# Attention logits and their row maximum in one VectorE instruction a head

## What was changed

The factor 64 ** -0.5 is multiplied once into the weights of the B and C query norms. Logits are then score plus bias, one `tensor_tensor_reduce` a head and part (local keys, cached keys), which also takes a running maximum: it starts at the sink logit for B or at -3e38, and the part of the cached keys continues from that of the local keys. Where there is nothing to add, a zero column is spread over the row. The separate `tensor_reduce` is gone; a drain stands between the two parts, and `lg_read` is counted by the last of the new instructions. The reciprocal is taken of two numbers, and a copy spreads them over 64 columns.

```diff
+        def nothing(l, n):
+            return par[:, l, C_ZERO:C_ZERO + 1].to_broadcast([P, n])
...
             if x["t"] == 0:
-                ins = nc.vector.tensor_scalar(lg[:, :, 0:nl], sc, L ** -0.5, None, ALU.mult)
+                bias = [nothing(l, nl)] * 2
             elif x["kind"] == "B":
                 m0 = (x["loc"][0] - x["t"] + 1) * P
-                nc.vector.scalar_tensor_tensor(lg[:, :, 0:nl], sc, L ** -0.5,
-                                               swamask[:, m0:m0 + nl].unsqueeze(1).to_broadcast([P, 2, nl]), ALU.mult, ALU.add)
+                bias = [swamask[:, m0:m0 + nl]] * 2
             else:
...
-                nc.vector.scalar_tensor_tensor(lg[:, :, 0:nl], sc, L ** -0.5, bias, ALU.mult, ALU.add)
+                bias = [rpb[:, h, m0:m0 + 8, :].rearrange("p m c -> p (m c)") for h in x["heads"]]
+            local = att[:, 16 + 2 * (i % 2):18 + 2 * (i % 2)]
+            top = local if x["ctx"] else att[:, a:a + 2]
+            for p in range(2):
+                floor = par[:, l, C_SINK + x["heads"][p]:C_SINK + x["heads"][p] + 1] if x["kind"] == "B" else -3e38
+                ins = nc.vector.tensor_tensor_reduce(lg[:, p, 0:nl], sc[:, p], bias[p], 1.0, floor, ALU.add, ALU.max,
+                                                     top[:, p:p + 1])
...
-            if x["ctx"]:
-                ins = nc.vector.tensor_scalar(lg[:, :, nl:n], ps[:, 1024:2048].rearrange("p (u c) -> p u c", u=2)[:, :, 0:PAST],
-                                              L ** -0.5, None, ALU.mult)
-            ins.then_inc(S["lg_read"], 1)
-            w = n
...
-                w = n + 1
-            dve.drain()
-            nc.vector.tensor_reduce(att[:, a:a + 2], lg[:, :, 0:w], AX.X, ALU.max)
-            dve.drain()
+            dve.drain()
+            if x["ctx"]:
+                for p in range(2):
+                    ins = nc.vector.tensor_tensor_reduce(lg[:, p, nl:n], bank(2 + p)[:, 0:PAST], nothing(l, PAST), 1.0,
+                                                         local[:, p:p + 1], ALU.add, ALU.max, att[:, a + p:a + p + 1])
+                dve.drain()
+            ins.then_inc(S["lg_read"], 1)
...
-                    nc.vector.reciprocal(att_rec(i - 1),
-                                         att[:, a:a + 2].unsqueeze(2).to_broadcast([P, 2, L])).then_inc(S["r_ready"], 1)
+                    nc.vector.reciprocal(att[:, a + 12:a + 14], att[:, a:a + 2])
+                    dve.drain()
+                    nc.vector.tensor_copy(att_rec(i - 1),
+                                          att[:, a + 12:a + 14].unsqueeze(2).to_broadcast([P, 2, L])).then_inc(S["r_ready"], 1)
...
+            for c in (C_SQN, C_NQN):
+                nc.vector.tensor_scalar(par[:, :, c:c + 1], par[:, :, c:c + 1], L ** -0.5, None, ALU.mult)
```

More of the change, by code:

```diff
@@ L100, in build @@
         cols = sb("cols", [P, 32])
-        att = sb("att", [P, 16])
+        att = sb("att", [P, 24])
         rt = sb("rt", [P, KT, NE])
@@ L1554, in logits_dve @@
             if x["t"] == 0:
-                ins = nc.vector.tensor_scalar(lg[:, :, 0:nl], sc, L ** -0.5, None, ALU.mult)
+                bias = [nothing(l, nl)] * 2
             elif x["kind"] == "B":
                 m0 = (x["loc"][0] - x["t"] + 1) * P
-                nc.vector.scalar_tensor_tensor(lg[:, :, 0:nl], sc, L ** -0.5,
-                                               swamask[:, m0:m0 + nl].unsqueeze(1).to_broadcast([P, 2, nl]), ALU.mult, ALU.add)
-            else:
-                m0, h = 7 - 2 * (x["t"] - 1), x["heads"][0]
-                bias = rpb[:, h:h + 2, m0:m0 + 8, :].rearrange("p h m c -> p h (m c)")
-                nc.vector.scalar_tensor_tensor(lg[:, :, 0:nl], sc, L ** -0.5, bias, ALU.mult, ALU.add)
+                bias = [swamask[:, m0:m0 + nl]] * 2
+            else:
+                m0 = 7 - 2 * (x["t"] - 1)
+                bias = [rpb[:, h, m0:m0 + 8, :].rearrange("p m c -> p (m c)") for h in x["heads"]]
[5 more added lines that the diff above has]
+                                                     top[:, p:p + 1])
             if l == 0 and i in LATE_AT:
                 nc.vector.tensor_copy(mrow(0, LATE_AT[i]), bank(2)[:, 256:512]).then_inc(S["mod_row"], 1)
-            if x["ctx"]:
-                ins = nc.vector.tensor_scalar(lg[:, :, nl:n], ps[:, 1024:2048].rearrange("p (u c) -> p u c", u=2)[:, :, 0:PAST],
-                                              L ** -0.5, None, ALU.mult)
-            ins.then_inc(S["lg_read"], 1)
-            w = n
             if x["kind"] == "B":
```

## The computation

```python
# B, latent block i: 3 blocks of local keys, 256 cached keys, one sink logit
l_loc = jnp.where(mask, jnp.einsum('bkgqd,bksd->bkgqs', qi, ki).astype(jnp.float32) * scale, NEG_INF)
...
# C, latent row r: 8 rows of 64 local keys with a bias, 256 cached keys
l_loc = jnp.einsum('bhqd,bhrkd->bhqrk', qr, kr).astype(jnp.float32) * scale + bias[None]
l_loc = jnp.where(col_mask[:, None, :], l_loc, NEG_INF).reshape(b, h, GRID_W, nloc)
l_ctx = jnp.einsum('bhqd,bhpd->bhqp', qr, ck).astype(jnp.float32) * scale
p = jax.nn.softmax(jnp.concatenate([l_loc, l_ctx], axis=-1), axis=-1).astype(v.dtype)
```

## Where the time went without the edit

| what | value |
| --- | --- |
| time, median of 3 runs | 2448.89 us (2447.66 to 2449.43) |
| span of the profiled execution | 2445.5 us |
| busy: PE, DVE, ACT | 89%, 65%, 45% |
| chain that ended last: PE, DVE, ACT | 76%, 13%, 5% |
| attention of layer 1, from the first scores | about 1597 to 1689 us |
| row maximum (L1576), C pairs of latent tiles | 16 of 1.75 us |
| reciprocal (L1591) | 40 of 0.95 us |
| steady attention, 1617 to 1674 us: PE, DVE, ACT busy | 54.0, 54.7, 40.8 of 57 us |

### Profiler output for the unedited kernel

The page is one execution under the profiler, slowest core; times in us unless marked ns, Lnnn a source line. Parts: engine busy times, 40 slices in busy tenths (PEclk is TensorE's granted clock), DMA queues, the critical chain, the costliest instruction groups (busy, mean ns, idle before and its releaser), DMA issues.

```text
span 2445.5 us, 52023 instructions
## 1 busy us (share of the span) xinstructions
PE 2182.3 (89%) x22734; PEld 1372.9 (56%) x22734; DVE 1592.7 (65%) x2501; ACT 1094.5 (45%) x1400; POOL 84.2 (3%) x94
## 2 busy tenths in 40 slices
PE   2999988777989999998999988887879999999894
PEld 1566678755545555554566678755554454444442
DVE  3656545577355454456746545586469999988796
ACT  3333412346142222213333422365347878877683
POOL 0000000000000000000000000000000111100001
PEclk7999979889989999999999979888869999999897
DMA  8210010052143435121211010010069999998895
GB/s 311 78 56 34 8 39 4 32 226 92 70 172 121 173 146 233 53 87 35 78 53 36 1 46 4 19 55 1 1 278 403 406 406 406 405 403 347 331 372 213
DMA packets 58290, 381.23 MB, mean 156 GB/s; under 512 B 7280, under 2 KB 8432, under 8 KB 16592
## 3 DMA queue, kind: packets, MB, share of 16 engines
q1 hardware_dynamic: 46704, 321.01, 33.4%
q0 software_dynamic: 11360, 56.89, 6.0%
HBM read 362.41 MB, written 15.47 MB: 155 GB/s over the span
## 4 chain that ended last, share of the span: by engine, by line
PE 76%; DVE 13%; ACT 5%; DVEq 2%; DMA 2%; issue 1%; SPq 1%; ACTq 0%; POOL 0%; PEldq 0%
PE ps L147 11%; PE ps L148 11%; PE ps L149 11%; PE ps L1983 7%; PE ps L1957 5%; PE ps L1959 5%; PE ps L1958 5%; PE ps L320 2%; PE ps L1259 2%; PE ps L1255 2%; PE ps L1243 1%; DVE att L1576 1%; PE ps L1512 1%; PE ps L1265 1%; DVE work L260 1%
## 5 line engine op out<-in xcount | busy, mean ns | idle before, releaser
L147 PE MATMUL ps<-scan,work 128*128 128x512 f16 (+1 forms) x1024 | 286.6, 304 | 40.1 <-DVE work L260 32.8
L148 PE MATMUL ps<-scan,work 128*128 128x512 f16 (+1 forms) x1024 | 287.7, 304 | 0.0
L149 PE MATMUL ps<-scan,work 128*128 128x512 f16 (+1 forms) x1024 | 284.3, 303 | 0.0
L1941 DVE SCALAR_TENSOR_TENSOR work<-ring,work 128x2048 f16<-128x2048 f32 x68 | 154.1, 2287 | 21.3 <-ACT work L1937 21.3
L1664 DVE SCALAR_TENSOR_TENSOR xT<-ps,mod,xT 128x128 f32<-128x128 f32 x208 | 102.3, 544 | 96.0 <-PE ps L149 96.0
L147 PEld LDWEIGHTS ps<-scan,work 128*128 128x128 f16 x1024 | 100.8, 98 | 112.3 <-issue 32.2
L147 PE MATMUL ps<-pj,scan 128*128 128x128 f16 (+1 forms) x544 | 152.2, 304 | 10.4 <-DVE pj L495 7.4
L1941 DVE SCALAR_TENSOR_TENSOR scan<-ring,scan 128x2048 f16<-128x2048 f32 x68 | 155.5, 2288 | 8.4 <-ACT scan L1937 8.4
L1941 DVE SCALAR_TENSOR_TENSOR pj<-hT,pj 128x2048 f16<-128x2048 f32 x68 | 152.5, 2284 | 6.3 <-ACT pj L1937 6.3
L148 PE MATMUL ps<-pj,scan 128*128 128x128 f16 (+1 forms) x544 | 154.9, 304 | 0.0
L260 DVE SCALAR_TENSOR_TENSOR work<-ring,work 128x2048 f16<-128x2048 f32 x52 | 118.5, 2288 | 55.8 <-ACT work L253 55.3
(11 more groups left out here) (416 smaller groups left out, 5081.4 us busy)
## 6 DMA issues: line engine op xcount, KB each, us to landing
ring<-in_e SPq DMA_DIRECT2D x136, 1024.0 KB, 8.4
hT<-in_e SPq DMA_DIRECT2D x68, 1024.0 KB, 8.0
ring<-in_d SPq DMA_DIRECT2D x33, 1024.0 KB, 6.5
ring<-in_wmod SPq DMA_DIRECT2D x24, 1024.0 KB, 9.3
ring<-in_win SPq DMA_DIRECT2D x24, 1024.0 KB, 4.9
pj<-in_wmod POOLq DMA_DIRECT2D x12, 1024.0 KB, 7.0
hT<-in_wmod POOLq DMA_DIRECT2D x12, 1024.0 KB, 15.9
yslots<-pj POOLq DMA_DIRECT2D x17, 512.0 KB, 8.6
```

What stands on the lines that cost most here:

```text
L147: nc.tensor.matmul(out, w[0], x[0], start=start, stop=False)
L148: nc.tensor.matmul(out, w[0], x[1], start=False, stop=False)
L149: return nc.tensor.matmul(out, w[1], x[0], start=False, stop=stop)
L1941: nc.vector.scalar_tensor_tensor(msplit(n)[1], mring(n), W_SCALE, msplit(n)[0], ALU.mult, ALU.subtract).then_inc(S["m_used"], 1)
```

## On the chip

The edit hardly moved the run time (+0.3%).

| | median, us | lowest to highest | executions | ratio to before, 95% interval |
| --- | --- | --- | --- | --- |
| before | 2448.7 | 2445.6 to 2450.5 | 20 | |
| after | 2456.3 | 2448.9 to 2462.9 | 20 | 1.003 [1.0022, 1.0038] |

A forecast was written before the change was run, and what follows sets the result against it. A TensorE-VectorE loop through one set of score banks bounds attention. Over 32 full pairs, plus 2 to 7 us with accumulator reads, less about 1.2 us a layer, leaves plus 2 us: 2451 us, range 2441 to 2465.

The forecast's parts named there:

- slower held a little less likely than no change: Whole kernel: chance of slower 0.35, within 0.2% 0.38, faster 0.27.
- VectorE and TensorE form a loop through one set of banks: Attention: next scores wait for VectorE's last read, its logits for TensorE's transposes of an older pair; 4.57 us where bare.
- The new instruction at the elementwise rate, with a read of the accumulator: Attention logits: 0.68 us for 512 columns; each maximum may need a read, four adding 0.3 to 0.4 us.
- the forecast's estimate of 2.15 us without reads: A C pair's two local and two cached instructions after the change, at the elementwise rate: about 2.15 us.
- The forecast's 4.85 us for the second C pair: Attention before the change: the second C pair's period, 4.85 us, against 4.57 at best afterwards.
- The sum, plus 2 us: Attention, both layers: release, accumulator reads and the last pair's shorter chain nearly cancel, leaving plus 2 us.
- plus 2 to 7 us for the later release: 32 full attention pairs: plus 2 to 7 us with accumulator reads, minus 4 us without.
- the shorter chain of the last pair: End of each layer's attention: the last pair's shorter chain gives back about 1.2 us a layer.
- The strongest way to faster, gaps of TensorE that close: Attention: accumulator hidden and early maximum closes TensorE's gaps, 0.3 us a pair, 2440 us; faster overall 0.27.
- The half-rate reduction that the forecast feared: Attention logits: a reduction at half the elementwise rate would cost over 1 us a pair, about 2490 us.

## Looking back

### Why the prediction was right, and what it left out

The forecast was 2451 us, between 2441 and 2465, with slower held a little less likely than no change; 2456.3 us was measured, 0.3% slower. That the number came out within 5 us is partly luck: most of the loss has a cause for which the forecast had no term.

The main cause of the loss is not in the code that was changed. The change frees 52 us of VectorE and gains nothing in sum, because it also lets go of the score banks later: over both layers the scores move apart by 3.9 us in all (5.6 where one pair met the lower clock), which spends the 4.3 us gained behind the last scores. Attention is 1.2 us longer in one profile and 0.3 us shorter in another (197.4 us before). The 7.6 us come mostly from TensorE's granted clock in the delta-rule scans, the stages ahead of each layer's attention, whose code is the same: 189.6 and 188.6 us at a mean clock of 0.84 and 0.85 in the longest execution, 186.2 and 187.1 us in another, against 185.6 and 183.4 us at 0.87 and 0.88 before.

- *VectorE and TensorE form a loop through one set of banks: right.* The forecast said that VectorE's saving would become waiting, since the next scores wait for its last read and its logits wait for TensorE's transposes. The idle time of the scores for VectorE grew from 4.6 to 10.6 us, and VectorE itself waits over 1 us a pair for transposes. With the banks of the local scores released as soon as they are read, the changed kernel is 10.4 us faster, and attention falls from 197.1 or 198.7 to 188.2 us. With the old, slow reciprocal put back behind the new logits, attention does not grow (196.1 us), so that saving was idle time.
- *The new instruction at the elementwise rate, with a read of the accumulator: right in kind, too dear in size.* The forecast priced the read at 0.1 us each, from ScalarE. It measured 0.08 us, about half of it hidden if the forecast's estimate of 2.15 us without reads is right: a C pair's four instructions take 2.32 us, not 2.45 to 2.55. Steady periods in layer 1 came out at 4.6 to 4.85 us, where 4.6 to 4.9 were forecast; behind a group of modulation matmuls a C pair took 5.13 us. The forecast's 4.85 us for the second C pair of the kernel before is that of the first such pair in layer 1; the next two took 4.72 us.
- *The sum, plus 2 us: right for attention, with a term left out for the rest.* For the attention stages it holds (between minus 0.3 and plus 1.2 us), by two terms: plus 2 to 7 us for the later release, where 3.9 to 5.6 were measured, and minus 2.4 us for the shorter chain of the last pair in two layers, where minus 4.3 were measured. It took the rest of the program as given, and that is the step that failed. In the longest execution the scans alone are 9.3 us longer; in another, which is 4.4 us above the profile before, they are 4.3 us longer. For the median the size is an estimate: the mean granted clock over whole executions was 0.931 in 90 of the kernel before and 0.928 in 20 of the changed one, which is 15 us more at the lower level, and one such us goes with 0.26 to 0.32 us of time from execution to execution of one kernel and with 0.38 us between the two profiles' scans. That makes 4 to 6 us of the 7.6.
- *Where that term comes from: shown in part.* Two VectorE instructions, 0.24 us together, whose result nothing reads, put at the start of the kernel before, give 2455.1 us; between the two scans they give 2451.9, behind both 2448.3, as before. The folded factor alone, which is two such instructions, gives 2451.5 us with attention unchanged. The factor as an operand of the new instruction, with no instruction added ahead of the first scan, gives 2452.0 in place of 2455.4 us. So two added instructions ahead of the scans can cost 3 to 7 us, by the clock, though nothing reads their result; they are about half of the change's loss, and the other half has no shown origin. Why something so small does it stays open: moved to where VectorE waits, the two instructions still cost as much; a scan was long in one profile although nothing ahead of it differed; and with the early release and no fold, 108 more VectorE instructions ahead of layer 1's scan left it as it was (183.7 us).
- *The strongest way to faster, gaps of TensorE that close: it exists, and needed another edit.* The short reciprocal alone closes them in the kernel before (17.96 us a tile of four pairs against about 18.5, and 18.8 with the change) and gives 2440.5 us, 0.9977 [0.9966, 0.9988]. The change with the local banks released early and without the folded instructions gives 2437.3 us, 0.9954 [0.9941, 0.9966], with attention at 187.8 us and the scans as before. The half-rate reduction that the forecast feared did not occur.

### What to carry to other kernels

Before fusing work into an instruction that reads a buffer, ask when that buffer is given back: moving a reduction ahead of the release puts it on the loop through the producer, and the saved engine time turns into waiting; release each bank when it is read. An effect of a few tenths of a per cent should be looked for stage by stage, also where nothing was edited, and compared with a control that adds harmless instructions; here such a control moved the time by 7 us at the start of the kernel, by 3 us between the scans and by nothing behind them. A reciprocal of a broadcast operand is best taken of the few numbers and copied: 0.4 in place of 0.95 us, and 5 us of attention in the kernel before.

### What the runs showed of the hardware

TensorE's clock, which stands at one of two levels, 1.2 and 2.4 GHz, was at the lower one for 48.2 and 43.9 us of the two scans before, and for 58.8 and 57.8 us in the longest execution after. These 24.5 us more at half speed go with 9.2 us more of time. The engine was busy in the scans without being full, 151 of 186 us with waits of about 1 us for VectorE in between, at a mean clock of 0.87; in attention, with 17 to 18.5 of 19 us busy in the steady pairs before, it held the upper level. The Trainium skill (page "TensorE: Matmul & The Clock Gate", section "What's actually happening") says that a gate sets the clock by how busy the engine has lately been, and that the moment of the change varies from run to run. The trace agrees: the changed kernel's scan of layer 0 stood at the lower level for 58.8 and 48.7 us in two executions. The Trainium skill says in the same section that the loss from raising the clock is under 1% of a typical kernel's span. The difference between the two kernels, 0.3%, is smaller than that, so the clock can be as large as the effect under study.

The kernel with the shortest attention, the changed one with the early release and without the folded instructions, also varies least: 1.3 us from lowest to highest, against 14 us for the change as made. Why was not tested.
